# Modulation pieces on GpSimd's queue with two slots of their own, weight pieces on SyncE's with three

**Profiler page.** The page is one execution under the profiler, slowest core; times in us unless marked ns, Lnnn a source line. Parts: engine busy times, 40 slices in busy tenths (PEclk is TensorE's granted clock), DMA queues, the critical chain, the costliest instruction groups (busy, mean ns, idle before and its releaser), DMA issues.

```text
span 1089.2 us, 25336 instructions; the slowest of 8 cores (1082.4 to 1089.2 us)
## 1 busy us (share of the span) xinstructions
PE 921.1 (85%) x11822; PEld 760.5 (70%) x11822; DVE 394.6 (36%) x757; ACT 150.8 (14%) x304; POOL 0.6 (0%) x8
## 2 busy tenths in 40 slices
PE   3687978799999999989799999788777777787876
PEld 1344547699895455689799999777767676776766
DVE  1777853564446778634312102321111111200001
ACT  3100011031002454532101000110000000100000
POOL 0000000000000000000000000000000000000000
PEclk9888989899999999989899999799999989989889
DMA  9999999999899999999999999999999999999994
GB/s 275 337 328 337 335 311 327 334 319 324 295 318 339 339 344 337 339 333 339 341 337 339 335 333 336 333 333 335 341 334 333 338 340 339 336 342 330 345 335 179
DMA packets 26543, 357.34 MB, mean 328 GB/s; under 512 B 3011, under 2 KB 3267, under 8 KB 3717
## 3 DMA queue, kind: packets, MB, share of 16 engines
q1 hardware_dynamic: 26439, 355.73, 97.2%
HBM read 355.19 MB, written 0.52 MB: 327 GB/s over the span
## 4 chain that ended last, share of the span: by engine, by line
DMA 54%; PE 35%; DVE 8%; issue 2%; SPq 0%; ACT 0%; DVEq 0%
DMA weight_ring<-w_mod 20%; PE bank L454 16%; DMA weight_ring<-w_up 14%; DMA weight_ring<-w_down 10%; DVE mod_acc L805 6%; DMA weight_ring<-w_in 6%; PE bank L704 6%; PE bank L547 6%; PE bank L727 4%; DMA weight_ring<-w_in_half 2%; DMA weight_ring<-w_out 2%; PE bank L713 1%; PE bank L538 1%; PE bank L687 0%; DVE region_f L934 0%
## 5 line engine op out<-in xcount | busy, mean ns | idle before, releaser
L805 DVE SCALAR_TENSOR_TENSOR mod_acc<-weight_ring,c_silu,mod_acc 128x512 f32<-128x512 f32 x352 | 237.6, 746 | 84.8 <-DMA weight_ring<-w_mod 84.7
L454 PE MATMUL bank<-region_x,weight_ring 128*64 128x68 f32 (+1 forms) x3456 | 219.3, 246 | 22.5 <-DMA weight_ring<-w_in 18.9
L454 PEld LDWEIGHTS bank<-region_x,weight_ring 128*64 128x64 f32 (+1 forms) x3456 | 212.3, 159 | 29.7 <-issue 15.7
L727 PE MATMUL bank<-region_v,weight_ring 128*64 128x68 f32 x2752 | 103.5, 236 | 53.5 <-DMA weight_ring<-w_up 41.7
L727 PEld LDWEIGHTS bank<-region_v,weight_ring 128*64 128x64 f32 x2752 | 97.5, 148 | 61.5 <-DMA weight_ring<-w_up 48.8
L704 PE MATMUL bank<-weight_ring,region_x 128*64 128x128 f32 x1376 | 94.8, 296 | 28.0 <-DMA weight_ring<-w_down 27.9
L621 PE MATMUL bank<-region_x,weight_ring 128*128 128x512 f32 x256 | 111.3, 594 | 0.0
L704 PEld LDWEIGHTS bank<-weight_ring,region_x 128*64 128x64 f32 x1376 | 85.8, 149 | 33.1 <-DMA weight_ring<-w_down 31.6
L704 PE MATMUL bank<-weight_ring,region_v 128*64 128x128 f32 x1376 | 87.3, 280 | 3.8 <-issue 3.8
L621 PEld LDWEIGHTS bank<-region_x,weight_ring 128*128 128x128 f32 x256 | 48.2, 190 | 58.4 <-issue 58.4
L704 PEld LDWEIGHTS bank<-weight_ring,region_v 128*64 128x64 f32 x1376 | 76.4, 139 | 7.3 <-issue 4.4
(11 more groups left out here) (158 smaller groups left out, 603.9 us busy)
## 6 DMA issues: line engine op xcount, KB each, us to landing
weight_ring<-w_mod SPq DMA_DIRECT2D x48, 2048.0 KB, 20.7
weight_ring<-w_up SPq DMA_DIRECT2D x43, 2048.0 KB, 25.6
weight_ring<-w_in SPq DMA_DIRECT2D x32, 2048.0 KB, 22.2
weight_ring<-w_down SPq DMA_DIRECT2D x21, 2048.0 KB, 26.7
weight_ring<-w_out SPq DMA_DIRECT2D x8, 2048.0 KB, 19.5
weight_ring<-w_in_half SPq DMA_DIRECT2D x12, 1024.0 KB, 16.0
weight_ring<-w_a SPq DMA_DIRECT2D x4, 2048.0 KB, 25.1
weight_ring<-w_b SPq DMA_DIRECT2D x4, 2048.0 KB, 21.7
```

Of the source, the lines that this page charges most:

```text
L454: i = mm(b[r:r + cols, at * WIN:at * WIN + wide], w[:, kt, n * P + r:n * P + r + cols], src(kt)[:, 0:wide], start=kt == 0, stop=kt == kts - 1)
L727: i = mm(group_bank(j)[r:r + P // 2, at * WIN:at * WIN + NARROW], w[:, kt, r:r + P // 2], window(h2_row, kt)[:, 0:NARROW], start=kt == 0, ...
L805: STT(dst, src, c_silu[:, kt:kt + 1], dst, ALU.mult, ALU.add).then_inc(mod_steps, 1)
```

**Old kernel.**

| what | value |
|---|---|
| profiled execution | 1090.98 us; span of its slowest core 1089.2 us |
| spans of the eight cores | 1082.4 to 1089.2 us |
| PE, PEld, DVE, ACT, POOL busy | 85%, 70%, 36%, 14%, 0% of the span |
| moved by DMA | 357.34 MB, mean 328 GB/s |
| SyncE's queue | 97.2% of the time of 16 DMA engines |
| chain that ended last | DMA 54%, PE 35%, DVE 8%, issue 2% |

**Task.**

```python
mod = silu(c) @ w_mod + b_mod                 # 2048 x 12288, a vector for the whole block
sh1, sc1, g1, sh2, sc2, g2 = split(mod, 6)
h = rms_norm(x, pre_mix_norm) * (1 + sc1) + sh1
q_a, k_a, v_a, f_b, q_b, i_b, g_b, gate_a, gate_b = split(h @ w_in)
y_a = sliding_window_sink_attention(q_a, k_a, v_a, sinks) @ w_branch_a
y_b = hgrn2_output(hgrn2_chunkwise(q_b, f_b, i_b, lb), g_b, norm) @ w_branch_b
merged = sigmoid(gate_a) * y_a + sigmoid(gate_b) * y_b
x = x + g1 * rms_norm(merged @ w_out, post_mix_norm)
h = rms_norm(x, pre_ffn_norm) * (1 + sc2) + sh2
y = conv_ffn(h, w_up, conv_w, conv_b, w_down)  # d_ff 5504
x = x + g2 * rms_norm(y, post_ffn_norm)
```

**Change tried.** Modulation pieces leave SyncE's queue: GpSimd issues them, one after the other, into slots 3 and 4 in turn, with two semaphores of their own, each as soon as VectorE has consumed the piece two before it (the second piece also waits for the second quarter of x). SyncE issues the other pieces in the same order as before, in turn through slots 0 to 2; of these, one is the shared slot of the half pieces between `IN_I` and `IN_GA`. From the first `up` piece on, slots 3 and 4 rejoin the turn of the weights.

```diff
--- before.py
+++ after.py
@@ -135,6 +135,9 @@
     return piece[0] == "in" and IN_I <= piece[1] < IN_QB
 
 
+WEIGHT_SLOTS = 3
+
+
 def ring_places():
 
 
@@ -142,36 +145,32 @@
 
 
 
-    head, middle, late = PLACE["in", IN_Q], PLACE["in", IN_I], PLACE["in", IN_GA]
-    places = [2 * (n % 2 if kind == "in" else 2 + n % 3) for kind, n in STREAM[:head]]
-    turn = [places[PLACE[piece]] for piece in
-            (("in", IN_Q - 2), ("mod", 4 * IN_Q - 3), ("mod", 4 * IN_Q - 2), ("mod", 4 * IN_Q - 1), ("in", IN_Q - 1))]
-    assert sorted(turn) == list(range(0, 2 * SLOTS, 2))
-
-    def rotate(n):
-        turn[:] = turn[n:] + turn[:n]
-
-    for _ in range(head, middle):
-        places.append(turn[0])
-        rotate(1)
-    shared = turn.pop(0)
-    for piece in STREAM[middle:late]:
+    turn = list(range(0, 2 * WEIGHT_SLOTS, 2))
+    spare = list(range(2 * WEIGHT_SLOTS, 2 * SLOTS, 2))
+    places, shared = [], None
+    for piece in STREAM:
+        if piece[0] == "mod":
+            places.append(spare[piece[1] % 2])
+            continue
+        if piece == ("in", IN_I):
+            shared = turn.pop(0)
+        if piece == ("in", IN_GA):
+            turn.append(shared)
+        if piece == ("up", 0):
+            turn = spare + turn
         if is_half(piece):
             places.append(shared + piece[1] % 2)
         else:
             places.append(turn[0])
-            rotate(1)
-    turn.append(shared)
-    for _ in STREAM[late:]:
-        places.append(turn[0])
-        rotate(1)
+            turn = turn[1:] + turn[:1]
     return places
 
 
 AT = ring_places()
 COVERS = [set(range(at, at + (1 if is_half(piece) else 2))) for at, piece in zip(AT, STREAM)]
 
-TURN = [AT[:n].count(at) for n, at in enumerate(AT)]
+TURN = [sum(AT[m] == at and (STREAM[m][0] == "mod") == (STREAM[n][0] == "mod") for m in range(n))
+        for n, at in enumerate(AT)]
 BEFORE = [sorted({max(m for m in range(n) if unit in COVERS[m]) for unit in COVERS[n] if any(
     unit in COVERS[m] for m in range(n))}) for n in range(len(STREAM))]
 PE_ORDER = [piece for piece in STREAM if piece[0] != "mod"]
@@ -301,6 +300,7 @@
         SS1, SS2, SS3 = bank[PROJ][:, 0:L], bank[PROJ][:, P:P + L], sums[:, 3 * P:3 * P + L]
 
         landed = [sem(f"ring{n}_landed") for n in range(2 * SLOTS)]
+        mod_landed = [sem(f"mod{n}_landed") for n in range(2)]
         x_landed = [sem(f"x_quarter{q}_landed") for q in range(4)]
         vec_landed, tab_landed, sink_landed, bias_landed, mask_landed, own_landed = (
             sem(n) for n in ("vec_landed", "tab_landed", "sink_landed", "bias_landed", "mask_landed",
@@ -335,7 +335,10 @@
 
         def piece_landed(eng, piece):
             n = PLACE[piece]
-            eng.wait_ge(landed[AT[n]], 16 * (TURN[n] + 1))
+            if piece[0] == "mod":
+                eng.wait_ge(mod_landed[piece[1] % 2], 16 * (TURN[n] + 1))
+            else:
+                eng.wait_ge(landed[AT[n]], 16 * (TURN[n] + 1))
             at = AT[n] * PIECE // 2
             return ring[:, at:at + len(COVERS[n]) * PIECE // 2]
 
@@ -392,6 +395,8 @@
             def load(n):
 
                 kind, k = STREAM[n]
+                if kind == "mod":
+                    return
                 for m in BEFORE[n]:
                     old = STREAM[m]
                     if old[0] == "mod":
@@ -403,16 +408,15 @@
                 elif kind == "in":
                     src = w_in[k] if k < IN_I else w_in_half[k - IN_I] if k < IN_QB else w_in[k - IN_HALVES]
                 else:
-                    src = dict(mod=w_mod, a=w_a, b=w_b, out=w_out, up=w_up)[kind][k]
+                    src = dict(a=w_a, b=w_b, out=w_out, up=w_up)[kind][k]
                 at = AT[n] * PIECE // 2
                 sp.dma_start(ring[:, at:at + src.shape[1]], src).then_inc(landed[AT[n]], 16)
 
             sp.dma_start(vec[:], vecs).then_inc(vec_landed, 16)
-            load(0)
             for q in range(4):
                 k = slice(q * QUARTER * T, (q + 1) * QUARTER * T)
                 sp.dma_start(flat(h_t)[:, k], x_t[:, k]).then_inc(x_landed[q], 16)
-            for n in range(1, len(STREAM)):
+            for n in range(len(STREAM)):
                 if STREAM[n] == ("in", IN_Q):
                     sp.dma_start(tab[:], tabs).then_inc(tab_landed, 16)
                     sp.dma_start(sink[:], sinks).then_inc(sink_landed, 16)
@@ -431,10 +435,22 @@
 
         @block.gpsimd
         def _(pool):
+
+            def load_mod(k):
+                n = PLACE["mod", k]
+                if k >= 2:
+                    pool.wait_ge(mod_steps, MOD_STEPS * (k - 1))
+                at = AT[n] * PIECE // 2
+                pool.dma_start(ring[:, at:at + PIECE], w_mod[k]).then_inc(mod_landed[k % 2], 16)
+
+            load_mod(0)
             pool.memset(ones[:], 1.0)
             for row in (o_att_row, o_hg_row):
                 pool.memset(row[:, HH * L:HH * L + SPARE], 0.0)
             pool.memset(eps[:], EPS).then_inc(consts_ready, 1)
+            pool.wait_ge(x_landed[1], 16)
+            for k in range(1, MODS):
+                load_mod(k)
 
         @block.tensor
         def _(pe):
```

**Effect.** New time over old: 1.0401, so slower.

The change makes the kernel slower: the ratio to the kernel before is 1.0401 (95% interval 1.0338 to 1.0463). In some executions of either kernel the cores of one die are held back, and ratios here leave these out; the two runs that remain after the change took 1123.86 and 1125.34 us.

What follows compares the result with a forecast made beforehand. The prediction took the kernel to be bound by its own DMA transfers. It summed 1086 + 13 (forget-gate stage) + 5 (start) - 4 (filled gaps) = 1100 us, range 1078 to 1125.

Steps and rivals of the forecast that it cites:

- no change beyond 2%: Whole kernel: the time stays within 2% of before, chance 0.62; faster by over 2% 0.05, slower by over 2% 0.33.
- That the kernel is bound by its transfers, so that idle DMA time moves the end: Whole kernel: 357 MB per core keep 16 DMA engines nearly always busy; only DMA time idled or filled moves the end.
- The head: 16 pieces at 6.8 instead of 6.2 us, of which weight pieces fill half, 5 us lost: At the start: two-slot refills slow 16 modulation pieces, 9 us, of which weight pieces fill half, leaving 5 us lost.
- A slot's round: Refill of one modulation slot: VectorE 5.4 us, transfer 6.2 us, GpSimd's issue 2 us; 13.6 us for a pair.
- The forget-gate stage: 17 us for a head instead of 15.3, 13 us lost: Forget-gate stage: with two modulation slots each head takes 1.7 us longer, times 8 heads, 13 us lost.
- A credit of 4 us for gaps near 200 to 300 us that weights would fill: Near 200 to 300 us: unblocked weight pieces fill DMA gaps worth about 5.5 us; 4 us credited.
- Nothing charged behind 460 us, where three slots keep two transfers queued: From about 460 us on: three slots keep two transfers queued, so no loss is charged.

**Why the prediction was wrong.**

The forecast was 1100 us, 1.3% slower, with 1078 to 1125 as the range, and no change beyond 2% as the likeliest case. The measured ratio is 1.040 (1.034 to 1.046). The sum pointed the right way, and its size was wrong: the time that two modulation slots lose in the head was put at 5 us, and 26.6 were lost.

**Main cause.** Modulation loads that have only two slots of their own can't cover their refills once the weight pieces come through a second queue. It takes both: with the second queue alone, on five shared slots, the ratio was 0.9997 (0.9955 to 1.0040); with the split alone, on one queue, 1.0117 (1.0078 to 1.0157); with both, 1.0401. In the trace the modulation slots are full or just released, the weight slots are full, VectorE works through a piece, and nothing is left to load: the DMA share between 50 and 200 us fell from 1.00 to 0.85, and the rate from 328 to 286 GB/s. Two repairs of the slots alone, with the second queue kept, gave back over half: a third modulation slot in the head made it 1.0165, and refilling each slot by halves 1.0184.

**That the kernel is bound by its transfers, so that idle DMA time moves the end.** Right in the main. From the first up product on, where no modulation is loaded, both kernels take about the same, 397.7 us before (691.5 to 1089.2) and 392.4 after; all of the loss lies ahead of it. But idle time in the head can be made good: with the second queue alone, on five shared slots, the share between 50 and 200 us was 0.95, the eighth modulation sum came 7.1 us late, and nothing of it was left at the end.

**The head: 16 pieces at 6.8 instead of 6.2 us, of which weight pieces fill half, 5 us lost.** This step failed, and it carries the miss: the eighth modulation sum came 26.6 us later, at 180.2 instead of 153.6 us. A slot's round was summed as 5.4 us on VectorE, a transfer of 6.2 us at the full 339 GB/s and 2 us for the issue, and the weight pieces were taken as filling. (Its 16 times 0.6 us is 9.6 us, not 9; that changes little.) For a modulation piece alone the sum was right: one took 8.2 us from issue to landing. But weight pieces do not wait for gaps. On the eight cores, pieces that met a transfer of SyncE's took 14.0 us (median of 79) and those that met none 9.3 (median of 35), and when all had landed the engines had nothing to do, with a share of 0.00 to 0.15 for 2 to 4 us at a time. How much of the 26.6 us comes from what: the split on one queue had the sum at 163.2 us, 9.6 us late; the same with seven weight pieces on ScalarE's queue at 176.7, another 13.5 us; the change itself at 180.2. With three modulation slots in the head, two queues kept, it was back at 163.6. And when: of the 26.6 us, 11.6 were there at the second sum (68.0 us, before 56.4), while the first three weight pieces, issued at 3.7 to 5.3 us, were landing; the other 15.0 came in the rounds behind it. With seven weight pieces on ScalarE's queue all of the 13.5 us was there at the second sum.

The Trainium skill, "DMA: Bandwidth & Descriptors", section "Issuing engines are not separate DMA queues", says that transfers issued by different engines run on the same 16 DMA engines and interleave. This case's trace agrees: with loads of both queues under way from 24 to 36 us, SyncE's moved 2.01 MB and GpSimd's 1.97 MB on the same engines. The same page of the Trainium skill, section "Queues, rings and completion order", says that a DMA engine takes turns between the queues that have work. Two equal halves fit with that.

**The forget-gate stage: 17 us for a head instead of 15.3, 13 us lost.** The mechanism was right, VectorE waiting for the refills of two slots, and the length nearly: three rounds of four pieces took 32.6, 34.0 and 40.9 us on VectorE, or 16.3, 17.0 and 20.5 us for a head. In the last of them two full weight pieces, issued at 446.3 and 447.8 us, shared the engines, and two modulation pieces took 17.9 and 23.4 us to land. TensorE's sums for two heads each came 31.35 us apart, as before (399.49 and 430.84, before 371.68 and 403.04), until the last group, which came 39.7 us behind the group ahead of it instead of 23.3: 16.4 us lost at that point. TensorE made part of that good later: from the first values product to the first up product the kernel lost 8.3 us (492.4 against 484.1), not 13.

**A credit of 4 us for gaps near 200 to 300 us that weights would fill.** It did not come: the share between 250 and 300 us went from 0.93 to 0.79.

**Nothing charged behind 460 us, where three slots keep two transfers queued.** This held: at the last forget-gate sum the kernel was 44.2 us late (501.9 against 457.7) and at the first up product 37.7, so it made up 6.5 us there, although the DMA share fell to 0.83 between 600 and 650 us, where TensorE was 98% busy.

**Explanations that fell.** Weights that run ahead of the modulation were not it: holding them to the stream's order left the ratio at 1.0432, in the head alone at 1.0384. GpSimd's issue by itself was not it either: exchanging the queues, so that SyncE carried the modulation, gave 1.0540, and with the hold as well 1.0443. In the head the exchange brought nothing without the hold (the eighth sum at 179.6 to 184.4 us on cores 0 to 3, against 177.2 to 181.4). With the hold it did: 169.0 to 176.5 us on the eight cores against 177.6 to 187.4. There a modulation and a weight piece go out 0.27 us apart, and the modulation piece landed first in all of 40 pairs when SyncE issued it, in 16 of 40 when GpSimd did.

**What stays open.** The change is 1.2 points slower than the kernel that had ScalarE issue the head's weights (1.0401 against 1.0279), and the two intervals just overlap. What of that rest, if any, is GpSimd's part and what the second queue behind the head, no run separates. Nor does one show by itself what sharing the engines cost in the rounds behind the second sum. A second queue of SyncE's or ScalarE's kind for the whole span wasn't tried.

**What to carry to other kernels.**

Before a stream gets a queue and slots of its own, add up one slot's round with everything in it: the consumer's time, the issue, and the transfer at the rate that is left while other queues are busy, not at the full one. If two rounds side by side don't fill the engines, the stream needs a third slot or a refill in smaller parts; both were worth over 2% here. With shared slots, one queue in a good order was here as good as two (0.9997). A change of slots and one of queues should be timed apart, since here neither alone cost what both did.

**What the hardware did that was not expected.**

A second queue was neither gain nor loss with enough slots behind it: 0.9997. And GpSimd's issue reached the engines late at times. One was issued at 363.62 us while nothing else was under way, and these stretches show the engines idle until about 366 us, some 2.4 us later (the forecast had 2 us for a whole issue, as an estimate):

```profile
364.00:366.00 2.00, 2.00 (x6) 0.85 (x5) 2.00 (x4) 0.00 (x0) 0.15 (x1) 1.00 0.00 0
366.00:368.00 2.00, 2.00 (x6) 0.86 (x5) 2.00 (x4) 0.00 (x0) 0.00 (x0) 1.00 0.99 360
```

Other issues of its found data moving sooner: one at 147.62 us had landed 8.2 us later.
